# Start order of the first loads, the last addition and the turned stores, and k-steps taken in pairs, in a two-layer streaming encoder

### Which function is being tuned?

```python
def layer(h, p_i, hist, S0, ...):              # DEPTH = 2, D_MODEL = 2048
    z = rmsnorm(h, g_mix) @ w_in               # 2048 x 6144, float32
    u, gp, q, k, v, gr = split(z, 6)
    y_pool = pool_mix(u, hist, ...) * silu(gp) # sliding means, per-group map
    o, S_new = retention(rotary(q), rotary(k), v, S0)   # 4 heads of 256
    o = groupnorm(o) * g_gn * silu(gr)
    h = h + concat(y_pool, o) @ w_out          # 2048 x 2048
    gate = sigmoid(rmsnorm(h, g_ple) @ w_pg)   # 2048 x 2048
    return h + gate * (p_i @ w_ple), new_hist, S_new
# 512 prompt tokens and 8 x 16 sample tokens go through both layers; then
y = rmsnorm(h, g_final)
```

### Which lines change?

The second half of the first weight pair, and the second group of x, are issued ahead of the wait for the first group; the fourth group of x waits for one more converted k-step. The two turned-back stores of the first token tile are issued ahead of the two stores of turned output. The last addition (sample tile) waits for the power of the prompt's mean squares, and the sample's mean is formed behind the second scaled output tile. A stream goes through its k-steps in pairs, both k-steps of a bank in a row, with the even step's jobs behind the second tile; the first four k-steps of the first stream, and the very last stream, keep their order.

```diff
@@ load_pair, SyncE
                     if m == 0 and kk == 0:
-
                         sp.dma_start(par[:], a["c_par"]).then_inc(par_in, 16)
+                    if m == 0 and kk == 1:
+                        load_x(sp, 1)
+
                         sp.wait_ge(x_in[0], 32)
-                        load_x(sp, 1)
@@ final stores, SyncE
                 sp.wait_ge(yt_done, i + 1)
                 sp.dma_start(a["y_prompt"][0:P, i * NW:(i + 1) * NW], y_tok[0][:, 0, i * NW:(i + 1) * NW]) \
                     .then_inc(y_out, 16)
+            for i in range(2):
                 sp.wait_ge(y_done, i + 1)
                 sp.dma_start(a["y_prompt_t"][:, i], HT[:, KTOK + i]).then_inc(y_out, 16)
@@ loads of x, GpSimd
-            for c, k in ((3, 1), (4, 4), (5, 7)):
+            for c, k in ((3, 2), (4, 4), (5, 7)):
                 po.wait_ge(a_lo, k)
                 load_x(po, c)
@@ end, VectorE
+            ve.wait_ge(rstd_done, 2 * DEPTH + 1)
             add_tile(NPT)
-            ve.wait_ge(ssq_done, 2 * DEPTH * G_OUT + G_OUT)
-            mean(nc.vector.tensor_tensor(ssq2[:], ssq[:, 0:2], ssq[:, 2:4], ALU.add))
-            mean.wait()
-            mean(nc.vector.tensor_tensor(msum[:, NPT:NT], ssq2[:, 0:1], ssq2[:, 1:2], ALU.add))
-            mean.wait()
-            nc.vector.tensor_scalar(ms[:, NPT:NT], msum[:, NPT:NT], 1.0 / D, EPS, ALU.mult, ALU.add).then_inc(ms_done, 1)
             ve.wait_ge(side_ready, ready("row", 2 * DEPTH))
             for k in range(KTOK, KT):
                 ...
+                if k == KTOK + 1:
+                    ve.wait_ge(ssq_done, 2 * DEPTH * G_OUT + G_OUT)
+                    ...
@@ stream, TensorE
-                for s in range(KT - 2):
-                    if s % 2 == 0 and q + s:
-                        pe.wait_ge(w_lo, q * PAIRS + (s // 2 + 3))
-                    if q == 0 and s == 1:
-                        pe.wait_ge(w_lo, 3)
+                if q == 0:
+                    for s in range(4):
+                        if s == 1 or s == 2:
+                            pe.wait_ge(w_lo, s // 2 + 3)
+                        for t in range(NT):
+                            tile(s, t)
+                        jobs(s)
+                for s in range(0 if q else 4, KT - 2, 2):
+
+                    pe.wait_ge(w_lo, q * PAIRS + (s // 2 + 3))
                     for t in range(NT):
                         tile(s, t)
-                    jobs(s)
+                        tile(s + 1, t)
+                        if t == 1:
+                            jobs(s)
+                    jobs(s + 1)
```

More of the change, by code:

```diff
@@ L1342, in _ @@
                     .then_inc(y_done, 1)
+                if k == KTOK + 1:
+                    ve.wait_ge(ssq_done, 2 * DEPTH * G_OUT + G_OUT)
+                    mean(nc.vector.tensor_tensor(ssq2[:], ssq[:, 0:2], ssq[:, 2:4], ALU.add))
+                    mean.wait()
+                    mean(nc.vector.tensor_tensor(msum[:, NPT:NT], ssq2[:, 0:1], ssq2[:, 1:2], ALU.add))
+                    mean.wait()
+                    nc.vector.tensor_scalar(ms[:, NPT:NT], msum[:, NPT:NT], 1.0 / D, EPS, ALU.mult, ALU.add) \
+                        .then_inc(ms_done, 1)
                 if k == KTOK + 4:
```

### What does the profiler show before the change?

One profiled execution on the slowest core, in us unless ns is written; L12 is line 12 of the kernel. 1 busy time (PEld: TensorE's weight loads), 2 busy tenths in 40 slices (PEclk: granted clock), 3 DMA queues, 4 the chain that ended last, 5 costly groups with the idle time before them and its releaser, 6 DMA issues.

```text
span 2469.8 us, 27263 instructions
## 1 busy us (share of the span) xinstructions
PE 2446.9 (99%) x11188; PEld 2012.1 (81%) x11188; DVE 1036.0 (42%) x1584; ACT 641.5 (26%) x1005; POOL 217.7 (9%) x329
## 2 busy tenths in 40 slices
PE   9999999999999999999999999999999999999997
PEld 7888888888887888888888788888888888888886
DVE  5443343443445234444543433434434542344444
ACT  6221221221232223322432122122122232232223
POOL 1101101101101000000010110110110100000001
PEclk9999999999999999999999999999999999999998
DMA  6343243343243333223242432432432433322322
GB/s 213 107 127 117 83 122 116 88 121 118 87 121 120 99 98 107 70 79 114 80 150 85 134 107 81 138 107 77 139 111 77 129 117 118 110 72 86 94 68 103
DMA packets 180396, 264.84 MB, mean 107 GB/s; under 512 B 16720, under 2 KB 128656, under 8 KB 178992
## 3 DMA queue, kind: packets, MB, share of 16 engines
q1 hardware_dynamic: 143040, 171.87, 23.0%
q0 software_dynamic: 23376, 77.79, 9.8%
q10 hardware_dynamic: 13856, 13.44, 2.3%
HBM read 226.02 MB, written 37.02 MB: 106 GB/s over the span
## 4 chain that ended last, share of the span: by engine, by line
PE 97%; DVE 2%; DMA 0%; issue 0%; ACT 0%; POOL 0%; DVEq 0%; SPq 0%; ACTq 0%; POOLq 0%
PE acc L1360 88%; PE side L1360 8%; PE osb L1586 1%; PE side L1436 0%; PE side L1549 0%; PE side L1489 0%; DMA raw<-in_w_in 0%; DVE st L1071 0%; DVE Sp L1087 0%; DVE Ss L1095 0%; DVE HT L1340 0%; DMA Z<-in_x_t 0%; PE osb L1360 0%; DVE Z L1250 0%; DVE HT L1239 0%
## 5 line engine op out<-in xcount | busy, mean ns | idle before, releaser
L1360 PE MATMUL acc<-Ahi,Whi 128*128 128x512 f32 x2048 | 812.0, 396 | 7.2 <-DVE Alo L850 4.0
L1360 PE MATMUL acc<-Alo,Whi 128*128 128x512 f32 x2048 | 799.1, 390 | 0.0
L1360 PE MATMUL acc<-Ahi,Wlo 128*128 128x512 f32 x2048 | 798.9, 390 | 0.0
L485 ACT ACTIVATE Whi<-raw 128x1024 fp32r<-128x1024 f32 x319 | 337.9, 1059 | 1479.0 <-PE acc L1360 1465.7
L846 DVE TENSOR_TENSOR Wlo<-raw,Whi 128x1024 fp32r<-128x1024 f32 x319 | 390.8, 1225 | 733.7 <-ACT Whi L485 733.3
L1360 PEld LDWEIGHTS acc<-Ahi,Whi 128*128 128x128 f32 x2048 | 385.4, 188 | 90.7 <-issue 10.7
L1360 PE MATMUL acc<-Whi,Ahi 128*128 128x512 f32 x1152 | 452.3, 393 | 0.0
L1360 PEld LDWEIGHTS acc<-Alo,Whi 128*128 128x128 f32 x2048 | 385.2, 188 | 81.7
L1360 PEld LDWEIGHTS acc<-Ahi,Wlo 128*128 128x128 f32 x2048 | 385.7, 188 | 79.6 <-issue 1.0
L1360 PE MATMUL acc<-Whi,Alo 128*128 128x512 f32 x1152 | 448.9, 390 | 0.0
L1360 PE MATMUL acc<-Wlo,Ahi 128*128 128x512 f32 x1152 | 448.2, 389 | 0.0
(11 more groups left out here) (196 smaller groups left out, 1401.0 us busy)
## 6 DMA issues: line engine op xcount, KB each, us to landing
raw<-in_w_in SPq DMA_DIRECT2D x384, 256.0 KB, 3.0
raw<-in_w_out SPq DMA_DIRECT2D x128, 256.0 KB, 3.2
raw<-in_w_pg SPq DMA_DIRECT2D x128, 256.0 KB, 3.2
Ss<-in_state_ret POOLq DMA_DIRECT2D x64, 256.0 KB, 5.1
out_new_ret_sample<-Ss POOLq DMA_DIRECT2D x64, 256.0 KB, 3.0
kv_parts<-stage ACTq DMA_DIRECT2D x16, 256.0 KB, 2.4
Z<-in_x_t POOLq DMA_DIRECT2D x4, 1024.0 KB, 5.6
Ss<-in_w_ple POOLq DMA_DIRECT2D x8, 512.0 KB, 5.2
```

Of the source, the lines that this page charges most:

```text
L485: nc.scalar.activation(Whi[:, p % 2], raw[:, p % 2], ACT.Copy).then_inc(w_hi, 1)
L1360: return nc.tensor.matmul(out, lhsT, rhs, start=start, stop=stop)
```

### How fast was the old version?

| | |
|---|---|
| time, median of 3 | 2471.99 us (2470.08 to 2472.39) |
| profiled execution, its own time | 2471.64 us |
| its span | 2469.8 us |
| TensorE (PE) matmul busy | 2446.9 us, 99% |
| VectorE (DVE) busy | 1036.0 us, 42% |
| ScalarE (ACT) busy | 641.5 us, 26% |
| GpSimd (POOL) busy | 217.7 us, 9% |
| chain that ended last | PE 97%, DVE 2% |
| DMA | 264.84 MB, mean 107 GB/s |

### Did it help?

Change in run time: -0.26%.

| | before | changed |
|---|---|---|
| time, median of 10 | 2472.01 us (2470.08 to 2472.81) | 2465.62 us (2463.60 to 2466.27) |
| profiled execution, its own time | 2471.64 us | 2466.18 us |
| its span | 2469.8 us | 2464.4 us |

The changed kernel takes 0.9974 of the time before, with a 95% interval of 0.9966 to 0.9983: 6.4 us less by the medians, 5.5 us less by the two profiled executions. The span of the changed kernel can be split against the span of before at three landmarks: the begin of the second stream, the begin of the last stream, and the last matmul of the last stream.

The account below looks back on a forecast made before the run. TensorE, busy 99% of the time, was taken as the bound. With streams and tail at nothing, 2472.0 - 5.5 (opening) + 0.5 (shared engines) = 2467.0 us, range 2462.5 to 2471.0.

Parts of the forecast that it names:

- the opening: Start of the kernel: TensorE's 4.02 us wait and 1.5 us at half clock both go, 5.5 us gained.
- the streams: Matmul streams after the opening: pairing two k-steps of a bank changes no work, matmuls still step by 0.227 us; nothing gained.
- the tail: Behind the last stream: rows perhaps 0.8 us sooner, square about 0.7 us later, stores fill the stretch; together about nothing.
- contention: In the opening, the earlier transfers share the engines with the first ones; 0.5 us taken back.
- The alternating distance of the jobs: In the streams, even steps' jobs come one tile earlier; given nothing, some us either way.
- the risk: Closer jobs stall TensorE 0.3 us in some 16 streams; with a slower tail about 2473.5 us; slower given 0.12.
- together about nothing: Net claim for the end: rows 0.8 us sooner against the square about 0.7 us later on ScalarE.

### Why was the prediction right, and what in it was not?

I predicted 2467.0 us; the kernel takes 2465.62 us, 0.9974 of the time before (0.9966 to 0.9983). The main cause is the one forecast, the opening: asked for early, the second half of the first weights and the second tile (the second group of x) are there when TensorE needs them, which is worth 4.7 us. Two terms that I set to nothing were 2.0 us (the streams) and -1.2 us (the tail). That they have opposite signs, so that the sum still came near, is luck.

**The opening: right.** I said that TensorE waits 4.02 us after its first k-step because the second half of the first weights and the second tile are asked for only when the first tile has landed, that it then runs at half its clock, and that both losses, 5.5 us, go, less 0.5 us for contention. In the trace the wait is gone, the second k-step begins at 11.24 instead of 15.13 us and the granted clock is 1.00 where it was 0.50. At the third k-step TensorE is 5.35 us ahead, at the second stream 4.7 us, which is 0.8 us less than the 5.5 us. The first matmul begins 0.3 us later, as the first group of x lands at 5.46 us instead of 5.15 us, and small delays between the third and the sixth k-step take back 0.66 us; that all of this is contention, as forecast, is likely but was not tested. With the opening's edits alone the kernel takes 2465.40 us, ratio 0.9975, and the lead of 5 us stays to the last stream; with the changed kernel's two early transfers put back and all else kept, it takes 2472.47 us, with a wait of 4.28 us and half the clock behind it. So asking early is the main cause of the measured gain.

**Why both halves were late: only partly seen.** The prediction treats the two transfers as two late things that must both come forward. With only the weights early, and with only the tile early, the second k-step begins at 11.03 and 11.00 us, without a wait. The tile was not late by itself: in the kernel before it had landed at 8.09 us, and its conversion stood behind that of the weights on ScalarE (12.94 us). Late were the weights, asked for at 6.02 us, behind the second group of x on their queue and 0.57 us after the third group on GpSimd's, and landed at 12.38 us; with the tile moved ahead they are asked for at 5.23 us, 0.28 us before the third group, and land at 7.98 us. Which of the two groups ahead of them held them back stays open, as no run took one of them away. Bringing the other one forward as well is worth about 1 us more: with one early TensorE waits 1.3 or 1.4 us before the third k-step and is 3.6 or 3.9 us ahead at the second stream, with both early 4.7 to 5.2 us. The Trainium skill, "DMA: Bandwidth & Descriptors", Issuing engines are not separate DMA queues, says that transfers from all issuing engines run on the same 16 DMA engines and interleave; the trace agrees, as the weights asked for on one queue and the third group of x asked for on another land within 0.3 us of each other before (12.38 and 12.16 us).

**The streams: the size was missed.** I argued that pairs change no work and that matmuls step by 0.227 us either way, which holds, and gave the new order nothing. I took the idle time printed beside the matmuls (7.2 us in all) as all the stalls there are. It is not: at the begin of each of the eight streams that follow a gate stream, TensorE comes to the fifth bank while ScalarE still empties it, and loses 0.25 us that is printed nowhere, since the modelled end of the matmul before covers it. With the pairs TensorE comes there after eight tiles instead of four, which gains 2.0 us in all; with pairs in the first two k-steps of those streams only, the lead is the same (6.73 against 6.65 us). The alternating distance of the jobs, which I held for the risk, cost nothing.

**The tail: the step that failed is "together about nothing".** I expected the power to fall from 1.37 to 0.55 us once no addition ran beside it, the rows to come 0.8 us sooner, and the square ahead of ScalarE's evacuations to start 0.7 us later. The power did get shorter, but to 1.04 us (the 0.55 us are those of a power of 128x1, and this one is of 128x4), so that the rows came 0.3 us sooner; the square started 1.32 us later (4.63 us behind the last matmul of the last stream instead of 3.31 us), and the evacuations behind it 1.05 us later. With them GpSimd's last store landed 1.2 us later, and that became the end: its closing drain runs 3.9 us from shortly behind that landing to 2464.13 us, behind SyncE's last store (2463.2 us). Before, the same drain ended beside SyncE's last store. The last matmul to the end: 21.8 us instead of 20.6 us. With the tail put back the kernel takes 2463.13 us, and the stretch is 20.6 us again. With the addition put back alone it is 21.0 us, so the late addition carries about 0.75 us of the loss, and the order of the stores with the later mean about 0.45 us. Of these two the trace points at the mean, which now stands between VectorE's scaled tiles, the last of which ends 0.48 us later behind the last matmul; neither was put back alone.

**Sum.** 4.7 + 2.0 - 1.2 = 5.5 us, the difference of the two profiled executions. The medians differ by 6.4 us; the interval of the ratio (4.2 to 8.4 us) holds both. The ten executions of one kernel spread by 2.0 to 2.7 us, and a stretch of half clock in the last stream, which some of the profiled executions have and some have not (below), is worth 1.6 us. So single times of these runs say little under 2 us, and I read the smaller terms from the traces.

### What carries over to other kernels?

Before the first wait of a load queue, ask for everything that the second step of the bottleneck engine needs: the wait costs twice, in idle time and in the clock behind it. Where matmul ends are modelled, look for stalls in the distances between starts, above all where a bank is reused and its emptier comes last in another engine's line; here touching that bank later took away 0.25 us in each of eight streams. Ahead of moving an operation away from a contended moment, follow what stands behind it on the next in-order engine: here a power shortened by 0.33 us was paid for with evacuations 1.05 us and a last store 1.2 us later.

### What did the runs show of the hardware?

- GpSimd's closing drain begins 0.2 us behind the landing of its last store and takes 3.91 us, before (2465.71 to 2469.62 us) and after (2460.22 to 2464.13 us), and 3.90 or 3.91 us in the other eight kernels; SyncE's, behind its own last store, takes under 0.02 us. In this kernel GpSimd's last store is free only if it lands some 3.9 us ahead of SyncE's.
- The power of 128x4 on GpSimd takes 1.37 us with VectorE's addition of two SBUF tiles beside it and 1.04 us without; with the addition put back beside it, it is 1.37 us again. The Trainium skill, "GPSIMD Engine Reference", Specifications, names VectorE instructions with two SBUF inputs as contending for GpSimd's SBUF interface; the trace agrees.
- TensorE waits 1.9 us in the last stream in every kernel (the longest wait for Wlo on the page). In seven of the ten profiled executions the granted clock then falls to 0.50, and in three (the tail put back; of the two early transfers only the tile early; both early and the fourth group of x asked for as before) it stays at 1.00, with the same wait at the same place; the stream takes 63.2 us there and 64.8 us in the others. The stretch of the changed kernel, and the one at the same place of the kernel with the tail put back:

```profile
2427.90:2431.40 3.50, 3.50 (x10) 2.72 (x9) 0.00 (x0) 0.51 (x1) 0.00 (x0) 0.51 0.00 0
```

```profile
2427.80:2431.30 3.50, 3.50 (x17) 2.88 (x16) 0.69 (x1) 0.56 (x2) 0.00 (x0) 1.00 0.00 0
```

- Waits of 1.30 and 1.42 us before the third k-step (one half of the opening early) left the clock at 1.00; waits of 4.02 us (the kernel before) and 4.28 us (both transfers put back) were followed by 0.50.
